# One attention job of all eight heads for the first block, and later first weight splits

## The diff under test

The first block's attention becomes one job: keys of eight heads are loaded in one transfer, the queries in four, each value tile has its own one of sixteen slots, and the queries of this job lie in the buffers of the MLP's hidden activations (`th`, `tl`), which are not in use yet. The clearing of these buffers' unused columns goes, and with it a wait of TensorE. The first split of each weight stream into halves moves in the plan from -60e3 to -30e3 (the `u` stream) and -32e3 (the `d` stream), with the second loads of weights, which are placed at the same point; the first block's plan runs from -100e3 to 0.

```diff
--- before.py
+++ after.py
@@ -1124,7 +1124,7 @@
 
     jobs = []
     for b in range(MB):
-        heads = UT // PROMPT[b] if b == 0 else 1
+        heads = 1 if b else SB_HEADS
         jobs += [Job(b, tuple(range(h, h + heads)), FIRST[b] + PROMPT[b], False) for h in range(0, SB_HEADS, heads)]
     jobs += [Job(MB - 1, (h,), PAST // P + 1, True) for h in range(SB_HEADS)]
     return jobs
@@ -1149,7 +1149,7 @@
 
 def value_slot(jobs, k, e, tile):
 
-    whole = len(jobs[k].heads) * jobs[k].keys <= NK // 2
+    whole = len(jobs[k].heads) == 1 and jobs[k].keys <= NK // 2
     return (NK // 2 * (k % 2) if whole else 0) + e * jobs[k].keys + tile
 
 
@@ -1160,9 +1160,10 @@
     used = {}
     ends = [k for k, un in enumerate(units) if un.members]
     for k, job in enumerate(jobs):
-        whole = len(job.heads) * job.keys <= NK // 2
-        if whole:
-            parts = [(e, 0, job.keys, 2 * (k % 2)) for e in range(len(job.heads))]
+        if len(job.heads) > 1:
+            parts = [(e, 0, job.keys, e * job.keys // UT) for e in range(len(job.heads))]
+        elif job.keys <= NK // 2:
+            parts = [(0, 0, job.keys, 2 * (k % 2))]
         else:
             parts = [(0, lo, min(lo + UT, job.keys), lo // UT) for lo in range(0, job.keys, UT)]
         for e, lo, hi, at in parts:
@@ -1469,7 +1470,13 @@
 
         def gen_start(end, i):
 
-            return -60e3 if i == 0 else plan.end[end[i - 1] - 1]
+            return -(30e3 if end is plan.u_end else 32e3) if i == 0 else plan.end[end[i - 1] - 1]
+
+        first_q = [t[:].rearrange("p a f n -> p (a f n)") for t in (th, tl)]
+
+        def queries(k):
+
+            return first_q if k == 0 else (qh[:, k % 2], ql[:, k % 2])
 
         @block.sync
         def _(sp):
@@ -1490,8 +1497,8 @@
                 load(kt[:, p, 0:ne * job.keys * P], kT[h0:h0 + ne, :, key0:key0 + job.keys * P])
                 for half in range(2):
                     ps = slice(64 * half, 64 * half + 64)
-                    load(qh[ps, p, 0:ne * nq], qT[h0:h0 + ne, 0:64, q0:q0 + nq])
-                    load(ql[ps, p, 0:ne * nq], qT[h0:h0 + ne, 64:128, q0:q0 + nq])
+                    for i, q in enumerate(queries(k)):
+                        load(q[ps, 0:ne * nq], qT[h0:h0 + ne, 64 * i:64 * i + 64, q0:q0 + nq])
 
             def load_v(k, e, lo, hi, at):
                 job = jobs[k]
@@ -1641,7 +1648,6 @@
         def _(pe):
             pe.wait_ge(s_c, 32)
             pe.wait_ge(s_cr, 2)
-            pe.wait_ge(s_cs, 3)
 
             def logits(u):
                 un = units[u]
@@ -1655,8 +1661,9 @@
                 key0 = (un.e * job.keys + un.lo) * P
                 q0 = un.e * P if job.sample else (un.e * PROMPT[job.block] + un.tile) * P
                 keys = kt[:, p, key0:key0 + un.n * P]
-                pe.matmul(dst, qh[:, p, q0:q0 + P], keys, start=True, stop=False)
-                mm = pe.matmul(dst, ql[:, p, q0:q0 + P], keys, start=False, stop=not un.first)
+                high, low = queries(un.job)
+                pe.matmul(dst, high[:, q0:q0 + P], keys, start=True, stop=False)
+                mm = pe.matmul(dst, low[:, q0:q0 + P], keys, start=False, stop=not un.first)
                 if un.first:
                     mm = pe.matmul(z[:, u % 2, (un.n - 1) * P:un.n * P], idr[:], dmr[:], start=False, stop=True)
                 mm.then_inc(s_z, 1)
@@ -1981,6 +1988,8 @@
                             act.wait_ge(s_full, k + 1)
                             act.activation(u, u, ACT.Relu).then_inc(s_rl, 1)
                             act.wait_ge(s_rl, cuts_before[b][gg] + n + 1)
+                            if n == 0 and b == 0 and gg == 0:
+                                act.wait_ge(s_z, job_last[0] + 1)
                             if n == 0 and (b or gg >= 2):
                                 pb, pg = (b, gg - 2) if gg >= 2 else (b - 1, NFG + gg - 2)
                                 act.wait_ge(s_full, plan.full("down", pb, pg, MTS[pb] - 1, 1))
@@ -2007,9 +2016,6 @@
 
         @block.vector
         def _(dve):
-            dve.memset(raw(th[:, :, :, TOKENS[-1]:MTS[-1] * P]), 0.0).then_inc(s_cs, 1)
-            dve.memset(raw(tl[:, :, :, TOKENS[-1]:MTS[-1] * P]), 0.0).then_inc(s_cs, 1)
-
             def negated_softplus(u):
                 un = units[u]
                 n = un.n * P
@@ -2170,7 +2176,7 @@
                     for j in range(MTS[b]):
                         t = rows_before[b] + j
                         yield chain_start(b, j, 1700.0)
-                        pool.wait_ge(s_cs, 3)
+                        pool.wait_ge(s_cs, 1)
                         pool.wait_ge(s_sq, t + 1)
                         pool.tensor_scalar(ss[:, j % 3, 1:2], ss[:, j % 3, 0:1], 1.0 / D, EPS, ALU.mult, ALU.add).then_inc(s_msq, 1)
                         pool.wait_ge(s_msq, t + 1)
```

## The program it belongs to

```python
def sb_block(q, q_pos, k, v, k_pos):          # 8 heads of 64, blocks of 128 queries
    z = jnp.einsum('bqhd,bkhd->bhqk', q, k) * SB_HD ** -0.5
    mask = (k_pos[None, :] < q_pos[:, None])[None, None]
    log_beta = jax.nn.log_sigmoid(z)
    l = jnp.where(mask, jax.nn.log_sigmoid(-z), 0.0)
    c = lax.cumsum(l, axis=3, reverse=True) - l
    w = jnp.where(mask, jnp.exp(log_beta + c), 0.0)
    return jnp.einsum('bhqk,bkhd->bqhd', w, v)

def finish(x, o_gla, gate, o_sb, gla_norm_g, w_out, norm2_g, w_up, w_down):
...
    mix = jnp.concatenate([og, o_sb.reshape(B, T, SB_WIDTH)], axis=-1).astype(x.dtype)
    h = x + mix @ w_out
    u = rmsnorm(h, norm2_g).astype(x.dtype) @ w_up
    return h + jnp.square(jax.nn.relu(u)) @ w_down
```

## The kernel as it stood

| | before |
|---|---|
| time, median of 3 runs (lowest, highest) | 3092.14 us (3089.63, 3092.16) |
| profiled execution: its own time; span | 3092.03 us; 3090.2 us |
| TensorE busy | 2975.8 us (96%) |
| VectorE busy; ScalarE busy; GpSimd busy | 1845.9; 1659.8; 590.9 us |
| TensorE in 840 to 850 us | busy 0.00 us, granted clock 0.68 |
| TensorE in 850 to 900 us, five stretches of 10 us | busy 4.21, 8.04, 5.96, 7.51, 5.63 us, granted clock 0.50 in each |
| TensorE in 1000 to 1150 us | busy 147.84 of 150 us, granted clock 1.00 |

### One profiled run, no edit

The page is one execution under the profiler, slowest core; times in us unless marked ns, Lnnn a source line. Parts: engine busy times, 40 slices in busy tenths (PEclk is TensorE's granted clock), DMA queues, the critical chain, the costliest instruction groups (busy, mean ns, idle before and its releaser), DMA issues. The chain is left out here.

```text
span 3090.2 us, 46927 instructions
## 1 busy us (share of the span) xinstructions
PE 2975.8 (96%) x17166; PEld 2540.0 (82%) x17166; DVE 1845.9 (60%) x3481; ACT 1659.8 (54%) x3225; POOL 590.9 (19%) x426
## 2 busy tenths in 40 slices
PE   8999999999878997999999999999999999999999
PEld 6877778777667887888888988888898888889998
DVE  3655655646546674666665677777757666653333
ACT  4444434443367884766765676666646555541111
POOL 0321513214225663333333100000000000000000
PEclk9999999999968998999999999999999999999999
DMA  6665645634465556687777565444465655556775
GB/s 199 181 196 171 199 131 161 195 116 130 134 205 170 183 188 212 227 280 256 245 262 265 184 208 194 167 167 169 171 210 190 237 178 193 200 192 224 278 278 217
DMA packets 282086, 615.39 MB, mean 199 GB/s; under 512 B 21170, under 2 KB 168643, under 8 KB 243971
## 3 DMA queue, kind: packets, MB, share of 16 engines
q1 hardware_dynamic: 281858, 612.40, 58.4%
HBM read 468.27 MB, written 144.05 MB: 198 GB/s over the span
## 5 line engine op out<-in xcount | busy, mean ns | idle before, releaser
L1829 PE MATMUL st_dp<-st_wd,st_th 128*128 128x512 f32 x2040 | 594.8, 397 | 0.0
L1805 PE MATMUL st_dp<-st_xh,st_wu 128*128 128x512 f32 (+2 forms) x2400 | 534.0, 359 | 0.0
L1805 PEld LDWEIGHTS st_dp<-st_xh,st_wu 128*128 128x128 f32 x2400 | 399.1, 189 | 59.3
L1829 PEld LDWEIGHTS st_dp<-st_wd,st_th 128*128 128x128 f32 x2040 | 374.5, 188 | 73.5 <-DVE st_ya L2124 0.4
L2124 DVE TENSOR_TENSOR st_ya<-st_ya,st_dp 128x512 f32<-128x512 f32 x544 | 367.6, 681 | 64.6 <-PE st_dp L1829 62.9
L2046 DVE TENSOR_TENSOR st_wl<-st_tp,st_wh 128x512 fp32r<-128x512 f32 (+2 forms) x336 | 202.7, 603 | 314.1 <-ACT st_wh L1896 312.2
L2034 DVE TENSOR_TENSOR_SCAN st_g<-st_z,st_g,st_a 128x511 f32<-128x511 f32 (+2 forms) x336 | 371.0, 1104 | 15.6 <-DVE st_g L2027 0.6
L541 PE MATMUL fr_pj<-fr_wl,fr_xh 128*128 128x512 f32 x816 | 332.3, 407 | 0.0
L1896 ACT ACTIVATE st_wh<-st_tp 128x512 fp32r<-128x512 f32 (+2 forms) x336 | 175.7, 523 | 289.8 <-PE st_tp L1669 289.6
L541 PE MATMUL fr_pj<-fr_wh,fr_xh 128*128 128x512 f32 x816 | 326.5, 400 | 3.1 <-DVE fr_xl L851 3.1
L1829 PE MATMUL st_dp<-st_wd,st_tl 128*128 128x512 f32 x1020 | 327.5, 395 | 0.0
(11 more groups left out here) (162 smaller groups left out, 5271.3 us busy)
## 6 DMA issues: line engine op xcount, KB each, us to landing
st_wu<-w_split SPq DMA_DIRECT2D x108, 1024.0 KB, 6.6
st_wd<-w_split SPq DMA_DIRECT2D x108, 1024.0 KB, 6.8
fr_wr<-in_w_in SPq DMA_DIRECT2D x96, 512.0 KB, 4.8
w_split<-st_wu SPq DMA_DIRECT2D x36, 1024.0 KB, 9.9
w_split<-st_wd SPq DMA_DIRECT2D x36, 1024.0 KB, 10.2
st_wu_raw<-in_w_up SPq DMA_DIRECT2D x30, 1024.0 KB, 5.7
st_wd_raw<-in_w_down SPq DMA_DIRECT2D x30, 1024.0 KB, 5.4
st_v<-v_split SPq DMA_DIRECT2D x72, 256.0 KB, 6.5
```

The costliest lines, as they stand in the source:

```text
L1805: mm = pe.matmul(dp[:, k % BANKS, 0:size], ww[:, c, f * P:(f + 1) * P], xx[:, c, at:at + size], start=(q == 0 and c == 0), stop=(q == 2 an ...
L1829: mm = pe.matmul(dp[:, k % BANKS, :], tt[:, p, f, j * P:(j + 1) * P], ww[:, f, n * 512:(n + 1) * 512], start=(q == 0 and f == 0), stop=(q ...
```

## Timing with the edit

New time over old: 1.0032, so close to no change.

The kernel after takes 3101.23 us (median), the kernel before 3091.59 us beside it: a ratio of 1.0032 with a 95% interval of 1.0021 to 1.0044, 9.6 us slower by the medians. One of the eight executions after ran at a granted clock of 0.56 and took 4857.38 us; the ratio leaves it out. The profiled execution after has a span of 3097.6 us, 7.4 us more than before. The engines' work is nearly the same; TensorE's added time is idle.

A forecast was written before the change was run, and what follows sets the result against it. Between the phases no engine is full: the first block's units run alone, and their start moves the end about one for one. The delay of 5.75 less 0.5 less 0.75 gave about 4.5 us more: 3096.5 us, range 3089 to 3102.

The forecast's parts named there:

- That the delay reaches the end: Dense work after the first block's lone attention: TensorE nearly always busy, so a later start moves the end about one for one.
- The rate of the load: First job's keys and queries: 3.1 MB at 280 to 344 GB/s, 9 to 11 us from about 849 us on.
- The forecast delay of 5.75 us: Start of the first attention unit: waiting for 3 MB, not 0.75 MB, adds 4.5 to 7 us; 5.75 in the sum.
- The credits: First block's attention units: savings of 0.5 us for waits between jobs and 0.75 us for later splits, subtracted from the delay.
- 0.5 us for waits between jobs: Later jobs of the first block hardly waited for loads; one whole job removes about 0.5 us at most.
- 0.75 us for the later splits: Splits moved ahead of the last units may find more slack as two 2 us pieces: credit 0.5 to 1 us.
- The strongest opposite case: First block's load and splits: transfers land by 855.5 us, splits fall wholly into slack; -1.5 us, 3090.5 us.

## Looking back

### Why the prediction was right in direction and half the size

**The main cause.** The first unit of attention waits for the keys and queries of all eight heads, 3 MB, where it waited for those of two heads, 0.75 MB. Nothing else runs beside it, so the whole wait is lost: the first logits came 15.93 us after the issue of the first keys, before the change 5.83 us, 10.1 us more. With the same job loaded in four pieces, and TensorE waiting only for the piece that it needs, the first logits came after 5.53 us and the kernel took 3090.3 us, 0.9992 of the kernel before (0.9983 to 1.0002).

**That the delay reaches the end** was right. The dense work after it took 2194.0 us before and 2193.9 us after, so a later start was a later end. It does so one for one only while the granted clock stays the same: in the profiles of two test kernels (the queries loaded to 128 partitions; the later splits alone) this part took 2191.6 and 2190.3 us, with a higher mean clock in some stretches of it (0.94 in place of 0.89 from 920 to 1000 us in the first). In the profile after the change the second phase happened to begin 2.45 us earlier, so that the spans differ by 7.4 us only, against 9.6 between the medians.

**The rate of the load was the term that was mis-sized.** The forecast assumed that larger transfers fill the engines and then move as full engines had moved before, at 280 to 344 GB/s for all 3.1 MB, a rate from stretches in which other transfers ran too. It got a first unit 10.3 to 12.8 us after the first issue, 4.5 to 7 us of delay; the delay measured is 10.1 us. The trace after shows two rates with the transfer engines full in both: 380 to 387 GB/s for the keys, which go to 128 partitions, and mostly 205 to 212 GB/s for the queries, of which each transfer goes to 64. 2.1 MB at 210 GB/s are 10 us. The rate for the queries stood by itself in no stretch that the forecast read: before the change they came in pieces of 128 KB, one issued each 0.65 us, which is 202 GB/s (131 KB / 0.65 us). That pace lies just under 205 to 212 GB/s, so the issue may have hidden the limit, and the forecast read the 232 GB/s at a share of 0.83 as room that larger transfers would fill.

**The 64 partitions were tested by themselves.** With the same bytes, runs and number of transfers, but each to 128 partitions (with other halves of the queries than the kernel needs), the queries moved at 379 to 389 GB/s, the first logits came after 11.14 us and the kernel took 3094.73 us, 1.0007 of the kernel before (0.9998 to 1.0017). So of the 10.1 us of delay 15.93 - 11.14 = 4.8 us are the half rate of the query transfers, and 11.14 - 5.83 = 5.3 us the larger load at the better rate. The forecast delay of 5.75 us is near that second part alone, in part by luck: at 379 to 389 GB/s the 3.1 MB take 8.1 to 8.3 us of the 11.14, an estimate that leaves about 2.9 us ahead of and behind the moving bytes, where the forecast had 1.3 us ahead of them and a lower rate. The Trainium skill states the rule (SBUF — State Buffer, section "Door 1: The DMA port swizzle"): partitions 0 to 63 reach only half of the ports that 128 reach, with about 218 GB/s as the limit against 436. The trace agrees (205 to 212 GB/s). The 379 to 389 GB/s here lie between that limit of 436 and the 328 that the same section of the Trainium skill gives for 1 MiB to 128 partitions. The same page of the Trainium skill (section "Can I just issue two DMAs to hit both halves?") says that two concurrent transfers, one to each half, serialize. The trace agrees in the main: transfers queued to the lower and then the upper half moved mostly 205 to 212 GB/s, and 250 in the one window in which the queue passed from one half to the other.

**The credits were too large.** The forecast gave 0.5 us for waits between jobs, which one job does away with, and 0.75 us for the later splits, which were to find slack near the end of the units. From the first logits to the end of the lone attention it took 42.72 us before and 42.56 us after, 0.16 us less in all. With the splits put back in the changed kernel it was 42.72 us again, so one job gained nothing there. With the later splits in the four-job kernel it was 43.29 us, and one unit waited 1.80 us for its job's last queries; beside these splits one job is thus worth 0.73 us (43.29 against 42.56, one profile each), and without it the later splits would have cost 0.57 us. The splits still cost the units nearly as much: in the middle they stretched one pair from 4.61 to 7.65 us, and the next took 4.23, a loss of 2.66 us; near the end they cost 0.55 us in a pair and 1.97 us in the last stretch (10.33 against 8.36 us), 2.52 us. In the time none of this shows: the four-job kernel with the later splits took 3091.34 us, 0.9996 of the kernel before (0.9986 to 1.0005).

**The sum** as measured: 10.10 us for the load less 0.16 us is 9.94 us, beside 9.6 us between the medians and an interval of 6.5 to 13.6 us. The strongest opposite case, transfers that land 7.8 us after the first issue and splits wholly in slack, failed on both counts: the first logits came 15.93 us after it, and the splits still cost 2.52 us. The forecast put 0.58 on a time within 0.2% and 0.35 on slower than that; the slower case came, by 0.32%. That 3101.23 us still lies in the stated 3089 to 3102 us is luck rather than reckoning: with 7 us of delay and no credit the forecast's own terms reach only 3092.14 + 7 = 3099.1 us.

### What to carry to other kernels

Merging loads saves issues, but the first consumer then waits for the last byte of the merged load; where it has nothing else to do, keep its first piece small and on a semaphore of its own, and let the rest land behind it. Before a load is enlarged, look for the rate of transfers of just this shape when the engines are full: a stretch that is limited by the issue, or filled with transfers to all partitions, does not tell it. Work that is moved along a latency-bound loop can cost nearly the same wherever the loop still has to run through it (here 2.66 and 2.52 us), and moving it may uncover a wait that it covered.

### What the runs showed of the hardware that was not expected

Transfers of 1 KB runs to 64 partitions moved 205 to 212 GB/s at a DMA share of 1.11, the same runs to 128 partitions 379 to 389 GB/s at a share of about 1.09. The busy share alone thus does not tell whether a full queue moves all that it could. Issuing also stretched while the queue was full: after the change the issue of the fourth query transfer took 1.30 us against 0.61 us for the first of the same size, and that of the eight value transfers 10.47 us (1.31 us each), where four of the same size had taken 2.13 us before (0.53 us each).
